# Norm seams of the first block: GpSimd's part given to VectorE, ScalarE and TensorE

## What was changed

GpSimd does nothing in the seams any more. ScalarE squares y from PSUM (y_square) and x from SBUF (x_square). VectorE scales, adds and makes x_lo in an order staggered by one tile each (seam). TensorE sums the squares of x tile by tile into PSUM (x_stat) and multiplies two strips together, the second three tiles behind the first (lead_pair). The gains of the norms have a tile of their own (g1), loaded once; parameters and tables of layer 1 are loaded during layer 0, and x is loaded in four parts. The loops over the output and down strips are unrolled, and the order of the first steps of the mixer is altered.

```diff
-            def norm_in(T, gcol, updated):
+            def x_square(m, T):
+
+                if m >= 2:
+                    act.wait_ge(stats_full, stats.now() + m - 1)
+                nc.scalar.activation(sq[:, m % 2, 0:T], xs(m, T), ACT.Square).then_inc(xsq_ready, 1)
...
+            def y_square(c):
+
+                act.wait_ge(strip_done, free.now() + 1)
+                if c >= 2:
+                    act.wait_ge(ss_added, yss.now() + c - 1)
+                nc.scalar.activation(sq[:, c % 2, 0:SEQ], acc[c % 2][:, 0, :], ACT.Square).then_inc(sq_ready, 1)
...
-            def post_update(Y, gcol):
-
-                wait_r()
-                for m in range(KT):
-                    link(nc.vector.scalar_tensor_tensor(Y[:, m, 0:SEQ], Y[:, m, 0:SEQ], gain(gcol, m), rY[:, 0:SEQ],
-                                                        ALU.mult, ALU.mult), y_scaled, ysc)
+            def seam(Y, post, pre):
+
+                wait_r()
+                for k in range(KT + 2):
+                    if k < KT:
+                        scaled(Y[:, k, :], post[k])
+                    if 1 <= k <= KT:
+                        added(Y[:, k - 1, :], k - 1)
+                    if k >= 2 and pre:
+                        x_rest(k - 2, pre[k - 2])
...
-            def store_y(Y, m, strips, between, T=SEQ):
+            def store_y(Y, c, strips):
 
                 a = wait_accumulated(strips)
-                link(nc.vector.tensor_copy(tile_of(Y, m, SEQ), a[:, 0, :]), evacuated, ev)
-                between()
-                dve.wait_ge(sq_ready, sqr.up())
-                return a
+                dve.wait_ge(sq_ready, ysq.up())
+                link(nc.vector.tensor_copy(Y[:, c, :], a[:, 0, :]), evacuated, ev)
+                split_lo()
...
-            def first_pair(T):
-
-                multiply([([(k, xh, xl, k) for k in range(KT)], next_slot(), T)],
-                         per_tile=lambda: pe.wait_ge(xl_ready, xlr.up()))
-                stats(T)
-                project(T)
+            def lead_pair(lag=3):
...
+                for m in range(KT):
+                    pe.wait_ge(xl_ready, xlr.up())
+                    tile(0, m)
+                    if m >= lag:
+                        tile(1, m - lag)
...
+                    if m:
+                        x_stat(m - 1, SEQ)
+                x_stat(KT - 1, SEQ)
+                for m in range(KT - lag, KT):
+                    tile(1, m)
...
-            def add_update(m, Y):
-                pool.wait_ge(y_scaled, ysc.up())
-                link(nc.gpsimd.tensor_tensor(xs(m, SEQ), xs(m, SEQ), Y[:, m, 0:SEQ], ALU.add), x_ready, xr)
```

More of the change, by code:

```diff
@@ L308, in gain, with gain1 @@
             return par[:, bass.ds(i + c, 1)]
+        def gain1(norm, m, after=0):
+            k = 32 * (now_layer[0] + after) + 8 * norm + m
+            return g1[:, k:k + 1]
         def halves(T):
@@ L489, in _, with x_tiles @@
         def _(sp):
-            sp.dma_start(x[:, :, META:], x_in).then_inc(x_in_sem, 16)
+            def x_tiles(j):
+                sp.dma_start(x[:, 2 * j:2 * j + 2, META:], x_in[:, 2 * j:2 * j + 2, :]).then_inc(x_rest_in if j else x_lead_in, 16)
+            for i in range(LAYERS):
+                sp.dma_start(g1[:, 32 * i:32 * i + 16], params1[i][:, C_PRE:C_PRE + 16]).then_inc(x_lead_in, 16)
+                sp.dma_start(g1[:, 32 * i + 16:32 * i + 32], params1[i][:, C_MPRE:C_MPRE + 16]).then_inc(x_lead_in, 16)
+            x_tiles(0)
+            sp.dma_start(stage[0][:, :], weights[0]).then_inc(staged[0], 16)
+            x_tiles(1)
+            sp.dma_start(stage[1][:, :], weights[1]).then_inc(staged[1], 16)
+            x_tiles(2)
+            x_tiles(3)
             sp.dma_start(x[:, :, 0:META], meta_in).then_inc(x_in_sem, 16)
@@ L640, in norm_in @@
                         act.wait_ge(x_ready, xr.up())
-                    nc.scalar.activation(xh[:, m, 0:T], xs(m, T), ACT.Copy, scale=gain(gcol, m)).then_inc(xh_ready, 1)
-                act.wait_ge(stats_full, stats.up())
-                inverse_rms(like(rB[:, 0:T], T), view(M[:, 0:2, :], T), r_ready, yr)
+                    elif m == 2:
+                        act.wait_ge(x_rest_in, 48)
+                    nc.scalar.activation(xh[:, m, 0:SEQ], xs(m, SEQ), ACT.Copy, scale=gain1(norm, m)).then_inc(xh_ready, 1)
+                    x_square(m, SEQ)
+                    if m == 1 and not updated:
+                        split_hi()
+                split_hi()
+                x_scale(SEQ)
+            def y_square(c):
[3 more added lines that the diff above has]
+                nc.scalar.activation(sq[:, c % 2, 0:SEQ], acc[c % 2][:, 0, :], ACT.Square).then_inc(sq_ready, 1)
             def post_norm():
+                yss.up(KT - 2)
                 act.wait_ge(stats_full, stats.up())
@@ L852, in mixer1, with conv_up @@
                 hi_of(xh[:, 3, 0:SEQ], PV[:, 3, :])
-            def conv_up(m, half):
+            def conv_up(m, half, ahead=False):
                 dst = (G, V)[half]
-                if half == 0:
+                if half == 0 and not ahead:
                     split_hi()
@@ L871, in conv_up, with down @@
                     prod.up()
[L873 to L877, removed]
+            def down():
+                for c in range(KT):
+                    split_hi()
+                    split_hi()
+                    y_square(c)
+                    split_hi()
             def layer1():
-                act.wait_ge(param_in, prm.up(32))
-                norm_in(SEQ, C_PRE, False)
-                prm.up(16)
+                norm_in(0, now_layer[0] > 0)
                 mixer1()
-                with loop(act, OUT1 // 2, [(stg[0], 16), (stg[1], 16), (free, 2)]):
-                    split_hi()
+                for c in range(OUT1):
+                    y_square(c)
                     split_hi()
@@ L1241, in layer2 @@
                 i = now_layer[0]
-                token_scale()
+                if i:
+                    token_scale()
+                else:
+                    x_scale(TALL)
                 ffn2(2 * i, lambda m: gain2(i, 1, m))
@@ L1302, in wait_r, with scaled, added, x_rest @@
                 dve.wait_ge(r_ready, rr.up())
[L1304 to L1325 removed]
+            def scaled(Y, post):
+                nc.vector.scalar_tensor_tensor(Y, Y, post, rY[:, 0:SEQ], ALU.mult, ALU.mult).then_inc(y_scaled, 1)
+            def added(Y, m):
+                dve.wait_ge(y_scaled, ysc.up())
+                nc.vector.tensor_tensor(xs(m, SEQ), xs(m, SEQ), Y, ALU.add).then_inc(x_ready, 1)
+            def x_rest(m, pre):
+                dve.wait_ge(xh_ready, xhr.up())
+                xlr.up()
+                nc.vector.scalar_tensor_tensor(xl[:, m, 0:SEQ], xs(m, SEQ), pre, xh[:, m, 0:SEQ].bitcast(F32),
+                                               ALU.mult, ALU.subtract).then_inc(xl_ready, 1)
+            def seam(Y, post, pre):
+                wait_r()
+                for k in range(KT + 2):
[5 more added lines that the diff above has]
+                        x_rest(k - 2, pre[k - 2])
             def mixer1():
@@ L1654, in layer1 @@
             def layer1():
-                dve.wait_ge(param_in, prm.up(32))
-                norm_in(SEQ, C_PRE)
-                mixer1()
[L1659 to L1665, removed]
@@ L1666, in layer1 @@
-                with loop(dve, FT, [(hi, 2), (free, 2), (data, 2), (ev, 2), (tap, 2), (cdone, 1), (ga, 1), (prod, 1),
-                                    (fhr, 1), (ffr, 1), (steps, 3)]) as m:
-                    for half in range(2):
[L1669 to L1682, removed]
+                if now_layer[0] == 0:
+                    for m in range(KT):
+                        x_rest(m, gain1(0, m))
+                        if m == 1:
+                            split_lo()
+                mixer1()
+                for c in range(OUT1):
+                    store_y(Y1, c, 1)
@@ new lines, in layer1 @@
+                seam(Y1, [gain1(1, m) for m in range(KT)], [gain1(2, m) for m in range(KT)])
+                split_lo()
+                wait_r()
+                conv_up(0, 0, True)
+                conv_up(0, 1)
+                with loop(dve, FT - 1, [(hi, 2), (free, 2), (data, 2), (ev, 2), (tap, 2), (cdone, 1), (ga, 1), (prod, 1),
+                                        (fhr, 1), (ffr, 1), (steps, 3)]) as m:
+                    for half in range(2):
+                        conv_up(m + 1, half)
@@ L1684, in _ @@
+                for c in range(KT):
+                    split_lo()
+                    split_lo()
+                    store_y(Yf, c, 3)
+                last = now_layer[0] == LAYERS - 1
+                seam(Yf, [gain1(3, m) for m in range(KT)], None if last else [gain1(0, m, 1) for m in range(KT)])
             folds = [0]
@@ L2208, in load @@
                 pool.dma_start(dst, src).then_inc(param_in, 16)
[L2210 to L2216, removed]
-                        add_update(m, Y)
```

(116 more changed lines are left out.)

109 lines of the change are left out of this document (56 added, 53 removed).

## The computation

```python
def rms_norm(x, g):
    xf = x.astype(jnp.float32)
    y = xf * lax.rsqrt(jnp.mean(xf * xf, axis=-1, keepdims=True) + EPS)
    return (y * g).astype(x.dtype)
...
    for l in range(DEPTH):
        h = rms_norm(x, norm_mix_pre[l])
        proj = h @ w_in[l]
        ...
        mix = jnp.concatenate([o_da, o_ret, o_pool], axis=-1) @ w_out[l]
        x = x + rms_norm(mix, norm_mix_post[l])
        h = rms_norm(x, norm_mlp_pre[l])
        y = conv_mlp(h, w_up[l], conv_w[l], conv_b[l], w_down[l])
        x = x + rms_norm(y, norm_mlp_post[l])
```

## The kernel as it stood

| | before |
|---|---|
| time, median of 3 (lowest to highest) | 3983.02 us (3975.6 to 3983.84) |
| span of the profiled execution | 3984.3 us |
| TensorE matmuls busy | 3709.1 us, 93% |
| VectorE busy | 2539.4 us, 64% |
| ScalarE busy | 1536.8 us, 39% |
| GpSimd busy | 927.2 us, 23% |

### Its profile

One profiled execution on the slowest core, in us unless ns is written; L12 is line 12 of the kernel. 1 busy time (PEld: TensorE's weight loads), 2 busy tenths in 40 slices (PEclk: granted clock), 3 DMA queues, 4 the chain that ended last, 5 costly groups with the idle time before them and its releaser, 6 DMA issues.

```text
span 3984.3 us, 64534 instructions
## 1 busy us (share of the span) xinstructions
PE 3709.1 (93%) x24514; PEld 3360.9 (84%) x24514; DVE 2539.4 (64%) x3375; ACT 1536.8 (39%) x2627; POOL 927.2 (23%) x812
## 2 busy tenths in 40 slices
PE   7987999698799969999999889998999999898998
PEld 5765888476588859998998889998999999798998
DVE  5667763566777367864446466868677434647677
ACT  2533332143333234544233444545445313435444
POOL 1123110312311043430002033334332000304332
PEclk9998999799799989999999999999999989998999
DMA  3111222211122313322110222322233212022233
GB/s 109 49 58 62 93 98 101 71 43 54 61 93 94 105 64 106 101 96 78 54 64 17 64 82 96 107 93 88 96 103 103 64 48 64 12 74 80 98 104 101
DMA packets 125017, 313.72 MB, mean 79 GB/s; under 512 B 48768, under 2 KB 48896, under 8 KB 124512
## 3 DMA queue, kind: packets, MB, share of 16 engines
q1 hardware_dynamic: 124064, 304.65, 23.9%
q0 software_dynamic: 704, 5.63, 0.4%
HBM read 307.99 MB, written 2.10 MB: 78 GB/s over the span
## 4 chain that ended last, share of the span: by engine, by line
PE 81%; DVE 6%; issue 6%; POOL 2%; SPq 2%; ACT 1%; DMA 1%; DVEq 0%; POOLq 0%; ACTq 0%
PE acc L2442 35%; PE misc L2870 21%; PE acc L2891 13%; PE acc L2508 3%; SPq L559 2%; PE acc L2849 1%; PE misc L2442 1%; DVE t_lo L1730 1%; DVE x_lo L1315 1%; PE misc L3049 1%; POOL probs_hi L2263 1%; DMA max_rows<-max_columns 1%; PE acc L2491 1%; DVE sumsq L1309 1%; PE misc L3024 1%
## 5 line engine op out<-in xcount | busy, mean ns | idle before, releaser
L2442 PE MATMUL acc<-x_hi,w_hi 128*128 128x264 f32 (+1 forms) x2192 | 632.6, 340 | 129.8 <-DVE x_lo L1315 90.0
L622 ACT CAST w_hi<-stage 128x1024 fp32r<-128x1024 f32 x312 | 325.9, 1046 | 1037.2 <-PE acc L2442 845.0
L2442 PE MATMUL acc<-x_lo,w_hi 128*128 128x264 f32 (+1 forms) x2192 | 619.5, 334 | 0.0
L2442 PE MATMUL acc<-x_hi,w_lo 128*128 128x264 f32 (+1 forms) x2192 | 617.5, 333 | 0.0
L1287 DVE TENSOR_TENSOR w_lo<-stage,w_hi 128x1024 fp32r<-128x1024 f32 x312 | 448.6, 1438 | 203.1 <-ACT w_hi L622 195.6
L2442 PEld LDWEIGHTS acc<-x_hi,w_hi 128*128 128x128 f32 x2192 | 379.6, 195 | 203.6 <-issue 91.2
L1715 DVE TENSOR_TENSOR w_lo<-stage,w_hi 128x512 fp32r<-128x512 f32 (+1 forms) x432 | 368.0, 854 | 160.6 <-ACT w_hi L920 157.2
L2442 PEld LDWEIGHTS acc<-x_hi,w_lo 128*128 128x128 f32 x2192 | 380.2, 195 | 36.7
L2442 PEld LDWEIGHTS acc<-x_lo,w_hi 128*128 128x128 f32 x2192 | 380.5, 195 | 35.8 <-issue 1.0
L920 ACT CAST w_hi<-stage 128x512 fp32r<-128x512 f32 (+1 forms) x432 | 261.0, 605 | 344.5 <-PE acc L2891 293.7
L2870 PE MATMUL misc<-t_hi,w_hi 128*128 128x264 f32 x1280 | 366.5, 286 | 0.0
(11 more groups left out here) (381 smaller groups left out, 8044.6 us busy)
## 6 DMA issues: line engine op xcount, KB each, us to landing
stage<-weights SPq DMA_DIRECT2D x568, 512.0 KB, 3.3
rotary_decay<-tables POOLq DMA_DIRECT2D x2, 2048.0 KB, 8.6
x<-x_in SPq DMA_DIRECT2D x1, 2048.0 KB, 8.4
lse_rows<-lse_columns SPq DMA_DIRECT2D x128, 0.5 KB, 2.0
max_rows<-max_columns SPq DMA_DIRECT2D x128, 0.5 KB, 2.0
out<-x SPq DMA_DIRECT2D x8, 256.0 KB, 2.1
rotary_masks<-tables SPq DMA_DIRECT2D x2, 784.0 KB, 4.5
consts<-consts POOLq DMA_DIRECT2D x2, 529.0 KB, 4.0
```

Of the source, the lines that this page charges most:

```text
L622: nc.scalar.copy(whi[p][:, :], stage[p][:, :]).then_inc(hi_ready, 1)
L2442: ins = mm(ps[:, b, 0:tn], ww, act_[:, kt, t0:t0 + tn], start=start and n == 0 and q == 0, stop=stop and n == last and q == 2)
```

## A guess before measuring

It took the first block's seams to be bound by a chain, not an engine's total. Savings of 42, 27, 12 and 13 us made 94, less 2 for TensorE's lower clock: 3891 us, range 3871 to 3914.

## On the chip

Faster: a run takes 1.8% less time than it did.

The changed kernel takes 3910.82 us (median of 4, 3907.49 to 3914.62), the kernel before 3979.39 us (4 runs): a ratio of 0.9824, 95% interval 0.9812 to 0.9837. About 69 us went.

What follows compares the result with a forecast made beforehand.

Steps and rivals of the forecast that it cites:

- What was to set the length of the new seam: Seams: VectorE's three operations per tile, 24 at 0.75 us, 18 us; TensorE ends both strips some 3 us later.
- The scale of y: Seams: squaring the last y from PSUM brings the post-norm scale about 4 us earlier.
- The third strip in the middle of a layer: Middle seam: both leading strips end at 319 us instead of near 341; 21 us less, twice, 42.
- The end of a layer: Layer's end: both leading strips end at 724 us against some 751, 27 us less.
- The end of the first stack: Block's end: first normed x at 1431 us instead of 1442.87, 12 us less.
- The start: Kernel's start: x in parts and constants asked for at once; second strip ends about 13 us earlier.
- The way to a slower kernel: Output and down projections: 1.6 us lost in each of 64 strips spends the 94, kernel 3993 us; slower 0.02.

## Looking back

### Why the prediction was right or wrong

The kernel was forecast at 3891 us, 92 us under the time before, from shorter seams; it takes 3910.82 us, inside the range, with 69 us gone. The direction and the place held, and VectorE did run undisturbed once GpSimd was silent. What was to set the length of the new seam was wrong, two terms were too large, one came right by luck, and the sum was too large.

**Main cause of the gain.** GpSimd left the seams. Before, in the middle of a layer, a tile went through an addition and a square on GpSimd, one after the other, 3.12 us per tile, and beside them VectorE's x_lo and its sum of squares took 1.64 and 1.42 us, against 0.75 and 0.69 us undisturbed (kernel before, timeline):

```profile
318.83 1.71 POOL L2222 TENSOR_TENSOR x<-x,y_mix 128x512 f32<-128x512 f32 x1
...
319.45 1.64 DVE L1315 SCALAR_TENSOR_TENSOR x_lo<-x,params,x_hi 128x512 fp32r<-128x512 f32 x1
...
320.62 1.37 POOL L2212 TENSOR_TENSOR squares<-x 128x512 f32<-128x512 f32 x1
...
321.12 1.42 DVE L1309 TENSOR_TENSOR sumsq<-sumsq,squares 128x512 f32<-128x512 f32 x1
...
321.95 1.71 POOL L2222 TENSOR_TENSOR x<-x,y_mix 128x512 f32<-128x512 f32 x1
```

With both of GpSimd's operations put back and all else of the change kept, the kernel took 3946.21 us, 35 us more than with the change: about half of the gain. With the additions alone back it took 3913.44 us, 2.6 more, and its first stack was 9.4 us longer, against 39.7 with both: one of the two nearly fits under TensorE's own 2.3 us per tile. Two things stay open. In the run with both, GpSimd also waited 5.9 us in a seam for TensorE's sums, so a part of the 35 us is not the old cost. And before, VectorE was as full as GpSimd in this stretch, so the trace does not say which of the two set the pace; no run puts the sums of squares back on VectorE. In the run with the additions back, a scaling on VectorE took 1.76 instead of 0.75 us and an addition on GpSimd 1.72 instead of 1.26 us while the two ran side by side. By the Trainium skill, SBUF — State Buffer, section SBUF: two separate sides, VectorE with two SBUF inputs and GpSimd take turns on one pair of ports; the trace agrees that they slow each other, with those rows.

**The second cause is the order.** The staggered order lets TensorE start 7 us earlier in each seam with a following projection. With the same operations in three sweeps the kernel took 3929.97 us, 19 us more. The runs do not add up one by one, since each is taken from the full change.

**The scale of y** was forecast about 4 us earlier, by squaring the last y straight from PSUM, and came so: 7.4 us after the last matmul (294.92) before, 3.3 us after it (290.58) now. It is read from the two traces, and no run isolates it. The rows, before and after:

```profile
301.71 0.63 ACT L630 ACTIVATE r_post<-r_post 128x512 f32<-128x512 f32 x1
```

```profile
293.22 0.63 ACT L645 ACTIVATE r_post<-r_post 128x512 f32<-128x512 f32 x1
```

**The third strip in the middle of a layer** was forecast 21 us earlier; counted from the last matmul ahead of the seam, it came 18.1 and 18.2 us earlier. The step that failed is that VectorE's 24 operations of 0.75 us set the length and TensorE ends 3 us after them, 21 us behind the scale; the third strip began 26.3 us behind it (293.85 to 320.12). VectorE ran faster than that (1.93 us for three), but TensorE was the chain for most of the seam: a sum of squares per tile took 0.86 us at the higher clock and 1.72 us at the lower, nearly four matmuls of 0.23 us at the higher, and the sum left these out. With the squares rounded, so that a sum is one row of 0.40 us, the kernel took 3893.50 us, and each seam with a projection behind it was 3.0 to 3.8 us shorter. Even there VectorE did not set the pace: a tile took 2.0 us, and the chain went round through ScalarE, VectorE and TensorE over the two buffers for squares. The Trainium skill, FP8 and Floating Point Precision, section TensorE Precision Notes, has true FP32 at four passes; the time here, 0.86 against 0.23 us, agrees, though the trace lists two rows for each sum.

**The pair of strips** gave nothing: with the second strip wholly behind the first the kernel took 3906.62 us. What a seam gains by the pair, 1.0 to 1.4 us, the loop that follows a middle seam gives back with 1.5 us (235.0 instead of 233.5 us in layer 0), since both weight buffers come free at once. The forecast counted no such loss.

**The end of a layer** was forecast 27 us shorter and was 27.5 us shorter to the third strip. That is luck in part: the forecast had the second strip end near 751 us before, and 24.8 us behind the last matmul after the change, and the third strip began at 755.45 us and 28.8 us behind, so that both were some 4 us too early. Before, TensorE stood still inside the second strip until 750.32 us, because the rotary tables landed only then, and after it ran at the lower clock for some us. The parameters, too, were loaded only after the last addition, and the last matmul was 28.2 us ahead of the next one, against 18.8 us in the middle of a layer; now it is 7.4 us at both. So some 9.4 us go with these loads, by comparison of the two seams; no run isolates them.

**The end of the first stack** was forecast 12 us shorter and was 12.8 us shorter.

**The start** was forecast 13 us shorter; 6.3 us came to the third strip and 3.8 us were left at the first attention scores. The constants asked for at once did not let TensorE start early: it started at 15.39 us, against 17.59 before, as it waited for the second strip's split, which VectorE ended at 14.93 us. Then the sums set its pace as in the seams, and the tables, asked for at 31.16 us, held the mixer until 39.24 us. With the load asked for at 20.05 us the scores came 2.2 us earlier (3905.96 us in all).

**The rest.** The first stack as a whole is 78.1 us shorter. The medians differ by only 69 us and the profiled spans by 71.8, and the unchanged second stack took 2531 to 2545 us in eight profiles of kernels in which its program is the same, with a granted clock of 0.88 to 0.97 in the same 130 us of it. The forecast had no term for that. In this pair of profiles it took back 6.2 us, and TensorE was at its lower clock level for 11 us more of it (163.4 against 152.4 us), which at half the rate is 5.5 us; whether the change has a part in that is open.

**The way to a slower kernel** that was feared, that ScalarE's squares ahead of the weight splits lose 1.6 us in each of the 64 strips of the output and down projections, did not come: in layer 0 the output strips took 33.6 us before and after, and the down strips 123.05 us.

### What to carry to other kernels

Cost a seam as a pipeline: for each engine, add what one tile takes on it, and for each ring that a small number of buffers closes, add what one turn takes; the largest is the pace. Here it went from 3.12 us per tile, with GpSimd and VectorE both full, to TensorE's 2.3 and, with rounded squares, to 2.0 us, where a ring over two buffers sets it. What one operation costs on an engine depends on what else is left there: GpSimd's additions alone cost 9.4 us of the first stack, additions and squares together 39.7. Work moved to TensorE has to be costed by its number type, not only by its shape (0.86 against 0.25 us of the chain for a sum of the same shape here); and a tile-wise order that brings the first result forward was worth 19 us, without any engine being faster.

### What the runs showed of the hardware that was not expected

- A sum by a matrix of ones over 128 x 512 unrounded squares stands as two rows and takes 0.86 us of the chain at the higher clock; over rounded squares it stands as one row of 0.40 us, like a strip's matmul, and takes 0.25 us of the chain.
- VectorE's operation on 128 x 512 has rows of 0.68 to 0.75 us, but eight in a row start 0.66 us apart (5.39 us for eight), eight additions 0.60 us apart (4.90 us): the rows overlap.
- With the same instructions, the granted clock in one stretch of the second stack was 0.88 in one profile and 0.97 in another while TensorE was busy 129.86 of 130 us in both, and the stack's time differed by up to 14 us. The longest (2545.3 us) had 163.4 us at the lower clock level, the shortest (2531.2 us) 135.8.
